# Moving the modulation-row transfers of a transformer layer from SyncE's queue to GpSimd's

**Profile.** How to read it: one execution, slowest core, us unless ns; L and a number is a source line. 1 busy time by engine, 2 the same in 40 slices (tenths; PEclk the granted TensorE clock), 3 DMA queues, 4 the chain that set the end, 5 groups by cost and what they waited for, 6 DMA issues and landing times.

```text
span 654.9 us, 7293 instructions; the slowest of 8 cores (638.2 to 654.9 us)
## 1 busy us (share of the span) xinstructions
PE 590.2 (90%) x3066; PEld 454.0 (69%) x3066; DVE 305.8 (47%) x469; ACT 163.4 (25%) x194; POOL 45.0 (7%) x59
## 2 busy tenths in 40 slices
PE   0699999798977988889879999999999999879995
PEld 0488888677866867778658888996786788433363
DVE  2898536274372552743653423565225646240003
ACT  5334413122131231221321321333124232020001
POOL 0131000000000000000000000000991000000000
PEclk9999999979989899899889999999999999979998
DMA  8999154635535456355372323747999464999991
GB/s 225 332 325 310 44 166 150 224 129 207 191 127 213 140 214 224 129 216 216 98 304 80 145 81 124 312 155 240 329 337 340 174 256 138 323 329 341 352 403 58
DMA packets 27488, 142.49 MB, mean 218 GB/s; under 512 B 3216, under 2 KB 3600, under 8 KB 17216
## 3 DMA queue, kind: packets, MB, share of 16 engines
q1 hardware_dynamic: 27456, 142.03, 61.8%
HBM read 141.75 MB, written 0.26 MB: 217 GB/s over the span
## 4 chain that ended last, share of the span: by engine, by line
PE 52%; DMA 18%; DVE 15%; ACT 8%; issue 5%; SPq 1%; DVEq 0%; ACTq 0%
PE bank L1070 11%; PE bank L1071 11%; PE bank L1072 11%; PE bank L1174 10%; DMA raw<-in_w_stream 10%; DVE ada_ring L713 7%; DMA ada_ring<-in_ada_t 7%; ACT whi_lo L477 6%; PE bank L1184 4%; DVE raw_lo L671 4%; DMA xT<-in_xt 1%; DVE tmpB L776 1%; ACT hid L530 1%; PE bank L1260 1%; PE bank L1193 1%
## 5 line engine op out<-in xcount | busy, mean ns | idle before, releaser
L1070 PE MATMUL bank<-h,whi_lo 128*128 128x512 f32 (+1 forms) x336 | 132.3, 394 | 20.9 <-DVE raw_lo L671 20.8
L671 DVE TENSOR_TENSOR raw_lo<-raw,whi_lo 128x2048 fp32r<-128x2048 f32 (+1 forms) x33 | 73.4, 2227 | 145.6 <-ACT whi_lo L477 145.6
L1071 PE MATMUL bank<-h,whi_lo 128*128 128x512 f32 (+1 forms) x336 | 131.0, 390 | 0.0
L1072 PE MATMUL bank<-h,raw_lo 128*128 128x512 f32 x288 | 115.6, 401 | 0.0
L477 ACT ACTIVATE whi_lo<-raw 128x2048 fp32r<-128x2048 f32 (+1 forms) x33 | 61.3, 1857 | 202.0 <-DMA raw<-in_w_stream 196.8
L1070 PEld LDWEIGHTS bank<-h,whi_lo 128*128 128x128 f32 x336 | 65.1, 194 | 38.3 <-DVE raw_lo L671 23.8
L1070 PE MATMUL bank<-hid,whi_lo 128*128 128x512 f32 (+1 forms) x220 | 79.1, 359 | 7.2 <-DVE raw_lo L671 7.2
L713 DVE SCALAR_TENSOR_TENSOR ada_ring<-ada_ring,c_row 128x1024 f32<-128x1024 f32 x56 | 66.8, 1220 | 32.2 <-DMA ada_ring<-in_ada_t 32.2
L1071 PE MATMUL bank<-hid,whi_lo 128*128 128x512 f32 (+1 forms) x220 | 78.5, 357 | 0.0
L1072 PE MATMUL bank<-hid,raw_lo 128*128 128x512 f32 (+1 forms) x220 | 78.4, 357 | 0.0
L1071 PEld LDWEIGHTS bank<-h,whi_lo 128*128 128x128 f32 x336 | 65.0, 194 | 12.6
(11 more groups left out here) (261 smaller groups left out, 726.0 us busy)
## 6 DMA issues: line engine op xcount, KB each, us to landing
raw<-in_w_stream SPq DMA_DIRECT2D x41, 1024.0 KB, 7.8
ada_ring<-in_ada_t SPq DMA_DIRECT2D x56, 512.0 KB, 4.4
rawz<-in_w_stream SPq DMA_DIRECT2D x8, 1024.0 KB, 6.4
ada_pro<-in_ada_t SPq DMA_DIRECT2D x7, 1024.0 KB, 10.2
rawx<-in_w_stream SPq DMA_DIRECT2D x6, 1024.0 KB, 8.7
rawy<-in_w_stream SPq DMA_DIRECT2D x6, 1024.0 KB, 9.6
rawh<-in_w_stream SPq DMA_DIRECT2D x6, 1024.0 KB, 22.4
lead<-in_w_stream SPq DMA_DIRECT2D x8, 512.0 KB, 11.9
```

Of the source, the lines that this page charges most:

```text
L671: dve.tensor_tensor(lo_of(n), raw_of(n), hi_of(n).bitcast(F32), ALU.subtract).then_inc(split_done, 1)
L1070: pe.matmul(out_, a[0], b[0], start=first, stop=False)
L1071: pe.matmul(out_, a[0], b[1], start=False, stop=False)
L1072: return pe.matmul(out_, a[1], b[0], start=False, stop=last)
```

**Old kernel.**

| | us |
|---|---|
| median of three runs | 674.94 |
| lowest, highest | 657.24, 704.6 |
| the profiled execution | 656.71 |
| its span on the slowest core (core 6) | 654.9 |
| spans of the other cores | 638.2 to 652.4 |
| TensorE busy on core 6 | 590.2 |
| VectorE, ScalarE, GpSimd busy | 305.8, 163.4, 45.0 |

**Task.**

```python
c_act = silu(c)
mod = c_act @ ada_w + ada_b                      # 9 * 1024 numbers: the modulation
sh1, sc1, gt1, sh2, sc2, gt2, sh3, sc3, gt3 = split(mod, 9)
h = modulate(rms_norm(x, norm_ffn1), sh1, sc1)
x = x + 0.5 * gt1 * swiglu(h, ffn1_w_gate, ffn1_w_up, ffn1_w_down)
h = modulate(rms_norm(x, norm_mix), sh2, sc2)
x = x + gt2 * hybrid_mixer(h, ...)               # dilated-window and forgetting attention
h = modulate(rms_norm(x, norm_ffn2), sh3, sc3)
x = x + 0.5 * gt3 * swiglu(h, ffn2_w_gate, ffn2_w_up, ffn2_w_down)
return rms_norm(x, norm_final)
```

**Change tried.** The 56 `rows` leave SyncE's program, and GpSimd issues them behind its small sums, each with the wait for `ada_used` that it had. SyncE's loop becomes the plain order of slots. Five raw buffers of a later stage (`rawx` and `rawy`) are declared 2048 wide in place of 2112 (`SLOT` for `WIDE`); no slot that uses them is wider than 2048, and what lies behind them in SBUF moves down.

```diff
-        raw_x = [twice(f"rawx{s}", [P, WIDE], where=post) for s in range(3)]
+        raw_x = [twice(f"rawx{s}", [P, SLOT], where=post) for s in range(3)]
...
-        raw_y = [twice(f"rawy{s}", [P, WIDE], where=post) for s in range(2)]
+        raw_y = [twice(f"rawy{s}", [P, SLOT], where=post) for s in range(2)]
...
-            def rows(s):
-                if s >= 2:
-                    sp.wait_ge(ada_used, s - 1)
-                else:
-                    sp.wait_ge(pro_summed, KC)
-                sp.dma_start(ada_ring[:, s % 2, :], ada_t[(2 * KC + s) * P:(2 * KC + s + 1) * P, :]).then_inc(ada_landed[s % 2], 16)
-
-            for n in range(LEAD, LEAD + 3):
-                load(n)
-            rows(0)
-            rows(1)
-            for i in range(1, GU_IT):
-                for j in range(5):
-                    rows(5 * i - 3 + j)
-                load(2 * i + 5)
-                load(2 * i + 6)
-            for n in range(2 * GU_IT + 5, N_FFN1):
-                if n - 2 * GU_IT - 5 + 5 * GU_IT - 3 < N_ADA:
-                    rows(n - 2 * GU_IT - 5 + 5 * GU_IT - 3)
+            for n in range(LEAD, N_FFN1):
                 load(n)
...
+            for s in range(N_ADA):
+                if s >= 2:
+                    pool.wait_ge(ada_used, s - 1)
+                pool.dma_start(ada_ring[:, s % 2, :], ada_t[(2 * KC + s) * P:(2 * KC + s + 1) * P, :]).then_inc(ada_landed[s % 2], 16)
```

**Effect.** Run time went down by 4.6%.

| | before | after |
|---|---|---|
| median, us | 666.96 (4 runs, 657.24 to 704.6) | 627.71 (4 runs, 626.7 to 628.84) |
| ratio, 95% interval | | 0.954 [0.950, 0.959] |
| profiled execution, us | 656.71 | 627.3 |
| its slowest core, us | 654.9 | 625.5 |

The ratio leaves out the two executions of before, 674.94 and 704.6, that a slower die disturbed.

A forecast was written before the change was run, and what follows sets the result against it. TensorE was taken to be held up by weight loads queued behind row waits on SyncE. The span 654.9 less 41.8 gave 613.1, plus 1.8 around it 614.9 us, range 606 to 638.

The forecast's parts named there:

- What bounds the kernel: First feed-forward: TensorE waits 28.0 us for weight slots whose loads SyncE issues late, behind five rows waiting for `ada_used`.
- The gain of the stage: First feed-forward and just behind it: without rows on SyncE, 41.8 us less, if nothing else takes the bound.
- Both sums: Two reckonings: 4.35, 34.4 and 3.0 us make 41.8; matmul counts give 40.9 us lost on core 6, 26.9 on core 0.
- GpSimd as issuer: Row transfers issued from GpSimd: usual issue time plus 0.9 us for contention beside a VectorE row sum, at no cost overall.
- L: Time from the sum that frees a ring place to the start of the sum on its new block: 5.1 us before, 6.0 forecast.
- VectorE's ring: Two-place row ring in the first feed-forward: VectorE's round 8.33 + 2L, 20.3 us, stays under TensorE's 22.04.
- the 9 us: Sign of a wrong prediction: VectorE's waits for `ada_ring` exceed 9 us in a round.
- The cover: Margin of VectorE's round under TensorE's in the first feed-forward: 1.7 us a round.
- The even load in time: Weight loads in a first feed-forward round: ready at 12.0 us, needed at 22.04, about 10 us to spare, even slot likewise.
- The rival that nothing changes: Loads bound by their transfers, not the queue, so moving rows saves only issue time inside waits: 657 us, chance 0.06.
- granted clock 1.00 throughout, all cores within a few us of each other: Sign expected in the profile after: TensorE at full clock and the cores' ends nearly equal.
- VectorE's ring costs a part (620 to 640): Rival: waits for rows make VectorE's round exceed TensorE's, for example 626 us at L = 7.9; chance 0.12.

The follow-up runs named there:

- x1: The kernel before, rows still on SyncE, with the first load moved behind the second row and the second behind the fourth: 624.51 us, ratio 0.950.
- y4: The kernel before with only `rawx` and `rawy` narrowed from `WIDE` to `SLOT`: 660.17 us, ratio 1.001.
- y3: The changed kernel with one chained memset on GpSimd ahead of each row, 1.3 us: 647.27 us, ratio 0.979.
- y1: The changed kernel itself, unaltered, run on a second chip: 646.06 us beside 659.66 before, ratio 0.981.
- z1: The changed kernel itself, unaltered, run on a third chip: 645.28 us beside 657.9 before.
- z4: The changed kernel with TensorE of odd cores held back at the first feed-forward, 6 to 8 us late: 627.17 us, ratio 0.951.

**Why the prediction was right, and where it missed.**

- **What bounds the kernel: right.** Two weight loads stood behind five waits for VectorE. x1 shows it by order alone.
- **The gain of the stage: right in size.** Both sums come out as the prediction has them. The stage lost nothing more: 963 matmuls where 958 were forecast, and cores at 611.0 to 613.8 us where the two sums gave 613.1, and 611 to 614.
- **GpSimd as issuer: right in its result, wrong in its parts.** L was taken as 6.0, of which 0.9 for a hold-up beside a row sum, seen in a small sum of GpSimd. There is none: all 56 issues on core 1 take 0.53 us at the median and 0.76 at most, and the 23 that fall beside a VectorE instruction with two SBUF inputs take 0.53 at the median too. This is as the Trainium skill infers ("SBUF — State Buffer", "Who interferes with whom"): writing descriptors is not held up by such an instruction.
- **VectorE's ring: right, and closer to its limit than forecast.** The landing grew, 4.4 to 5.7 at the median, and that is not GpSimd's doing, as x1 has 5.4 from SyncE. Rows now travel beside a weight load: on core 1 those that share at least half of their way with one land after 6.3 us at the median, and those with less, or none, after 5.1 and 3.9. VectorE's waits for rows came to 79.7 us, 8.0 a round; in the prediction's terms a round waits 2L - 4.51, so L was 6.2 there, and 4.9 on core 7 with its 52.4 us. Single rounds passed the 9 us that the prediction named as a sign of being wrong (10.5 on core 1) without a wait of TensorE, so that sign was set too low. The cover was thin, some 1.3 us a transfer and less than 2.3; the prediction had it at 1.7 us a round, less than y3 found, where each of the two waits of a round grew by 1.3.
- **The even load in time, DMA engines, addresses: right.** No wait of TensorE; y4 shows no effect of the addresses.
- **The rival that nothing changes: it fell.** The rule of the Trainium skill that spreading issues over engines saves only the time to initiate them ("DMA: Bandwidth & Descriptors", "Issuing engines are not separate DMA queues") gave 657 and a chance of its own. The time was not 657; but x1 bears out what is sound in it: a second issuer was not needed, only an end to the waits ahead of the loads.
- **The step that missed** is "granted clock 1.00 throughout, all cores within a few us of each other". The sum has no term for a lower clock behind this stage: it took 0.2296 us for a matmul as given, because the stretches of before without a stall that it looked at showed nothing else. On the chip of the result a spell on cores 0 and 1 costs 12 us, which is the whole difference between 614.9 and 627.7. On the chips of y1 and z1 early spells add 20, and 646 and 645 are what remains. In hindsight the spans of before held a hint: the cores of a pair differed by 11 to 14 us, and the change would bring them into step.
- **Where luck helped.** 627.7 lies inside the range, but the range reached that high for other reasons, VectorE's ring at L = 8.5 and a median above the profiled execution. The time even lies where the prediction put its rival "VectorE's ring costs a part (620 to 640)", and on no core did TensorE wait for what that ring holds up. On the two other chips the same kernel took 646 and 645, outside the range.

**What to carry to other kernels.**

Where one queue carries two streams, place each issue by when its wait is satisfied, not by the block that it belongs to; moving a stream to another engine does the same. Either way the two streams then travel at the same time, and the ring must cover longer landings. A stall that is removed also removes what it hid: ask what TensorE's clock does to the new bound, and look at several chips. It can pay to let the two cores of a pair start their heavy stretches some microseconds apart: on the one chip where it was tried, holding back the odd cores by 6 to 8 us gave back 18.

**What the hardware showed that was not expected.**

- A granted clock of 0.81, neither of the two levels, in spells that begin on both cores of a pair at the same time, 0.2 us apart in every case, counted on each core from its own start. That holds even where the cores restarted 4.7 us apart (cores 6 and 7 of y3), and the neighbouring pair of the same die can be at 1.00 meanwhile. The early ones begin at 35 to 40 us and last 159 to 161 us in every program that has them, while TensorE goes on working. The late ones begin 6 to 16 us after the restart of the last feed-forward and last until TensorE's work ends; but in the profile of after the clock had fallen 10 us ahead of the restart, so the restart itself isn't what sets one off, and the distance of a pair there stands only for how far apart its cores run. In the early one the matmul of 512 columns takes 130 / 497 = 0.262 us for 0.228.
- The late one goes with the step of a pair (24 of 34 against 0 of 22). For the early one this is open: without a stagger it is on 17 of 48 pairs, with one on 0 of 8 in the profiles, and one execution of z4 has the marks of it. Why in-step pairs sometimes go without, and why chips differ so much, is open too.
- A row transfer from GpSimd lands in 3.5 us at best on core 1, one from SyncE in 3.1.
